# Front part of an encoder layer: a third rotation buffer, x loads one tile further ahead, another order of the first weight loads

### What is the reference?

```python
h = rms_norm(x, norm_pre_w[l])                # x: (8, 4096, 1024)
proj = h @ w_in[l]                            # 5648 columns
aq, ak, av, bqkv, ba, bb, mq, z = jnp.split(proj, pts, axis=-1)
aq = apply_axial_rope(rms_norm(aq.reshape(b, s, A_HEADS, HEAD_DIM), q_norm_w[l]), ang_row, ang_col)
ak = apply_axial_rope(rms_norm(ak.reshape(b, s, A_KV_HEADS, HEAD_DIM), k_norm_w[l]), ang_row, ang_col)
...
mix = jnp.concatenate([y_a, y_b, y_m], axis=-1) * jax.nn.silu(z)
x = x + rms_norm(mix @ w_out[l], norm_post_w[l])
```

### Which lines change?

- `ra` has a third buffer, laid over `wbf[1]`; L415 of unit u waits for the scalings of unit u-3. Before `wbf[1]` is cast at the end, POOL waits until all scalings are done.
- SP issues the load of each x tile one tile earlier. Its own wait, that the normal three tiles before has freed the buffer, stays.
- POOL issues the first weights ahead of npre and nw; the gate columns get a semaphore `f_wg` of their own, waited for just ahead of their cast, so that `f_par` counts two loads.

```diff
+        NR = 3
         ra = [T("ra%d" % i, [128, 4, 512], F32) for i in range(2)]
+        ra.append(wbf[1][:].rearrange("p k n -> p (k n)").bitcast(F32).rearrange("p (a n) -> p a n", a=4))
...
-            for t in range(NX, 6):
+            for t in range(NX, 7):
                 load_x(t)
...
-                t = tile_of(u) + 2
+                t = tile_of(u) + 3
...
+            pool.dma_start(out=wst[0][:], in_=w_in_v[:, :, 0:512]).then_inc(c.w_in_sem[0], 16)
             pool.dma_start(out=npre[:, :, 0], in_=c.npre_d).then_inc(f_par, 16)
             pool.dma_start(out=nw[:], in_=c.qkw_d).then_inc(f_par, 16)
-            pool.dma_start(out=wst[0][:], in_=w_in_v[:, :, 0:512]).then_inc(c.w_in_sem[0], 16)
             pool.dma_start(out=wst[1][:], in_=w_in_v[:, :, 512:1024]).then_inc(c.w_in_sem[1], 16)
-            pool.dma_start(out=wgf[:], in_=w_in_v[:, :, 3072:3088]).then_inc(f_par, 16)
-            pool.wait_ge(f_par, 48)
+            pool.dma_start(out=wgf[:], in_=w_in_v[:, :, 3072:3088]).then_inc(f_wg, 16)
+            pool.wait_ge(f_par, 32)
...
+            pool.wait_ge(f_wg, 16)
             pool.tensor_tensor(wg[:], wgf[:], npre[:].to_broadcast([128, 8, 16]), ALU.mult).then_inc(f_wv, 1)
...
             for i in range(2):
+                if i == 1:
+                    for k in range(2):
+                        pool.wait_ge(f_q[k], NU)
                 pool.wait_ge(c.w_in_sem[i], 32 + 16 * (1 - i))
...
-            dve.wait_ge(f_par, 48)
+            dve.wait_ge(f_par, 32)
...
-                b = u % 2
+                b = u % NR
...
-                if u >= 2:
-                    dve.wait_ge(f_q[0], u - 1)
-                    dve.wait_ge(f_q[1], u - 1)
+                if u >= NR:
+                    dve.wait_ge(f_q[0], u - NR + 1)
+                    dve.wait_ge(f_q[1], u - NR + 1)
```

More of the change, by code:

```diff
@@ L156, in stage_front @@
         f_par, f_wq, f_wv, f_rope = S("f_par"), S("f_wq"), S("f_wv"), [S("f_rope0"), S("f_rope1")]
+        f_wg = S("f_wg")
         f_mm, f_val, f_sum = S("f_mm"), S("f_val"), S("f_sum")
@@ L249, in scale_v @@
                     pool.wait_ge(q_out[u % 2], 32 * (u // 2))
-                pool.tensor_tensor(qst[u % 2][:, 1], ra[u % 2][:, 1], rs[u % 2][:], ALU.mult).then_inc(f_q[1], 1)
+                pool.tensor_tensor(qst[u % 2][:, 1], ra[u % NR][:, 1], rs[u % 2][:], ALU.mult).then_inc(f_q[1], 1)
             for u in range(NU):
-                b = u % 2
+                b = u % NR
                 pool.wait_ge(f_ra, 4 * (u + 1))
@@ L393, in scale_u @@
                     dve.wait_ge(q_out[u % 2], 32 * (u // 2))
-                dve.tensor_tensor(qst[u % 2][:, 0], ra[u % 2][:, 0], rs[u % 2][:], ALU.mult).then_inc(f_q[0], 1)
+                dve.tensor_tensor(qst[u % 2][:, 0], ra[u % NR][:, 0], rs[u % 2][:], ALU.mult).then_inc(f_q[0], 1)
             for t in range(4):
```

### What does the profiler show before the change?

One profiled execution on the slowest core, in us unless ns is written; L12 is line 12 of the kernel. 1 busy time (PEld: TensorE's weight loads), 2 busy tenths in 40 slices (PEclk: granted clock), 3 DMA queues, 4 the chain that ended last, 5 costly groups with the idle time before them and its releaser, 6 DMA issues. The chain is left out here.

```text
span 2935.7 us, 97295 instructions; the slowest of 8 cores (2895.9 to 2935.7 us)
## 1 busy us (share of the span) xinstructions
PE 2627.1 (89%) x36369; PEld 1738.1 (59%) x36478; DVE 1685.0 (57%) x2683; ACT 1736.1 (59%) x4052; POOL 1017.1 (35%) x960
## 2 busy tenths in 40 slices
PE   2777689997999859999999899999999999996998
PEld 1333444443444347777777677777777777773454
DVE  2565547734777525656555455666666666673444
ACT  2555469933444337777776666677777777761121
POOL 4555645414000023433343333434344444430000
PEclk9899889998999979999999999999999999997999
DMA  6544231124111262322322332232333332217984
GB/s 180 153 109 111 60 98 58 57 82 158 62 65 65 72 132 46 75 46 48 73 46 34 74 46 44 44 50 52 51 50 55 54 52 51 51 29 222 307 270 131
DMA packets 387044, 254.23 MB, mean 87 GB/s; under 512 B 256640, under 2 KB 358672, under 8 KB 386336
## 3 DMA queue, kind: packets, MB, share of 16 engines
q1 hardware_dynamic: 372608, 194.94, 29.2%
q0 software_dynamic: 13984, 53.07, 5.4%
HBM read 172.18 MB, written 75.76 MB: 84 GB/s over the span
## 5 line engine op out<-in xcount | busy, mean ns | idle before, releaser
L1499 ACT ACTIVATE sb_pT<-ps 128x384 bf16<-128x384 f32 (+1 forms) x2816 | 1135.3, 488 | 447.4 <-PE ps L1469 441.1
L1469 PE MATMUL ps<-sb_qt,sb_kT 128*128 128x384 bf16 (+1 forms) x2816 | 912.7, 326 | 46.0 <-DMA sb_vp<-v_s 23.1
L1486 PE MATMUL ps<-sb_vp,sb_pT 128*128 128x129 bf16 x8192 | 929.2, 222 | 12.8 <-issue 12.7
L1486 PEld LDWEIGHTS ps<-sb_vp,sb_pT 128*128 128x128 bf16 x8192 | 700.8, 98 | 189.7 <-issue 23.5
L1415 POOL TENSOR_TENSOR sb_Sp<-sb_St,sb_EDC 128x512 f32<-128x512 f32 x126 | 140.3, 1114 | 712.5 <-DVE sb_St L1226 712.5
L1469 PEld LDWEIGHTS ps<-sb_qt,sb_kT 128*128 128x128 bf16 x2816 | 275.6, 98 | 120.1 <-issue 62.9
L711 PE MATMUL ps<-sb_hT,sb_wbf 128*128 128x512 bf16 x1002 | 238.2, 382 | 15.4 <-POOL sb_wbf L520 13.8
L1199 DVE TENSOR_TENSOR sb_NI<-ps,sb_msk 128x256 f32<-128x256 f32 x256 | 108.4, 424 | 236.2 <-PE ps L1088 235.8
L1200 DVE COPY sb_W<-ps 128x768 f32<-128x768 f32 x256 | 242.4, 947 | 0.0
L1084 PE MATMUL ps<-sb_W 64*64 64x64 f32 x5120 | 193.4, 222 | 11.6 <-issue 10.7
L660 PE MATMUL ps<-sb_hT,sb_wbf 128*128 128x512 bf16 x753 | 181.5, 382 | 9.3 <-PEq L102 5.7
(11 more groups left out here) (208 smaller groups left out, 4239.9 us busy)
## 6 DMA issues: line engine op xcount, KB each, us to landing
sb_xt<-x SPq DMA_DIRECT2D x64, 512.0 KB, 5.2
sb_BQ<-bT_s SPq DMA_DIRECT2D x128, 192.0 KB, 6.6
sb_wst<-w_in POOLq DMA_DIRECT2D x11, 2048.0 KB, 12.4
szT_s<-sb_fst SPq DMA_DIRECT2D x128, 128.0 KB, 1.9
sb_EG<-grow_s SPq DMA_DIRECT2D x128, 128.0 KB, 5.1
sb_sz<-szT_s SPq DMA_DIRECT2D x32, 512.0 KB, 8.8
out<-sb_yt POOLq DMA_DIRECT2D x32, 512.0 KB, 7.3
bT_s<-sb_fst SPq DMA_DIRECT2D x96, 128.0 KB, 1.9
```

The lines of the kernel that those rows point to most:

```text
L1469: pe.matmul(ps[:, hh % 3, 0:w * 128], kT[:, g, n * 128:(n + 1) * 128], qt[b % 2][:, j * w * 128:(j + 1) * w * 128], start=True, stop=True) ...
L1486: i = pe.matmul(acc(j, a), pT[hh % NP][:, hs(a)], vp[:, kt, g, 0:129], start=(kt == 0 and a == 0), stop=(kt == NT - 1 and a == w - 1))
L1499: act.activation(out=pT[hh % NP][:, 0:w], in_=ps[:, hh % 3, 0:w], func=AF.Exp, scale=SCALE).then_inc(a_p, 1)
```

### What were the times without the change?

| | us |
|---|---|
| three runs | 2929.92, 2980.91 (median), 3169.02 |
| profiled execution, time | 2937.28 |
| its slowest core (core 6), span | 2935.7 |
| spans of the 8 cores | 2895.9 to 2935.7 |
| mean granted TensorE clock of the cores | 0.958 to 0.965 |

### What did the forecast say?

The first part was taken to wait on a chain between DVE's L415 and POOL's scaling, no engine being full. From 2937.3 us: loop -79.7, start -12.3, given back +4, total -88, forecast 2849 us; range 2828 to 2890.

### Faster or slower?

New time over old: 0.9649, so faster.

The changed kernel took 2833.3 us in the median of four runs (2827.0 to 3000.6), the kernel before 2957.4 in four beside it. The ratio of the times is **0.9649 [0.9615, 0.9683]** (in brackets the 95% interval), some 103 us. Executions in which the cores of one die ran at a lower clock than the others are left out of every ratio here.

The account below looks back on a forecast made before the run.

Parts of the forecast that it names:

- Two rings: First part (`stage_front`): DVE's L415 and POOL's scaling hold each other, mean 7.59 us a unit; ACT's x wait the next ring.
- The signs named ahead: New profile: first cast near 28 us, third cast group near 50, units 5.5 apart, x wait mostly gone, PE over 45 of 50.
- rivals 1 to 3: Loop, DVE waiting at POOL's port: 6.5, 7.0 or 8.4 us a unit; 2881, 2897 or 2952 us; chances 0.12, 0.11, 0.04.
- port allowance: Loop: 0.4 us a unit added for DVE beside POOL, one POOL instruction of 1.26 missed in every third unit.
- forecast 5.5 us a unit: Loop: period of one pair of output chunks for 512 tokens while x is normalised, 32 periods; before, mean 7.59.
- the floor: Loop: shortest period about 5.1 us a unit, from the DVE ring's 5.05 and PE's 5.2, a little high.
- rival 2: Port, hard: a normal finding POOL busy waits until POOL rests; mean 7.0 us a unit, total 2897 us, chance 0.11.
- The last five units: End of the loop, without x: 5.0 us a unit, PE's 5.2 less the transposes and a little lost; before 7.06.
- Start: Before unit 2: first cast at 28.4 instead of 39.29, third cast group 8.5 us sooner, further 3.8 at unit 2; -12.3 us.
- further 3.8: Start: unit 2's L415 no longer stands from its first square's end, 71.86, until 75.72 for L250; 3.8 us gained.
- Given back: Units 3 to 5: the two 2 MB loads behind the casts slow the x loads; 4 us lost (0 to 8).
- Its worth is inside the 5.5: Loop: loading x one tile further ahead removes ACT's wait, otherwise the next ring; no separate gain counted.

### Why was the prediction right, and where its size was off?

**Direction, mechanism, range.** The forecast of 2849 stands against an execution of 2836.95; the range held it. Two rings stood in the first part, the edits cut both, and PE is what is late next, with DVE's ring of 4.97 right behind it. The signs named ahead came, except that units are 5.0 and not 5.5 us apart: L422 waits for ACT's square, not POOL (8.0 us in 20 times); ACT's x wait fell to 3.4 us; PE works 49.58 of 50 at full clock; the normal in steady units takes 0.74 (0.737 to 1.080 from 101.6 to 222.2), where rivals 1 to 3 had it wait:

```profile
L390 DVE TENSOR_SCALAR sb_hb<-sb_xt,sb_ss x20: 737/744/1080, 101.6 to 222.2; 128x1024 bf16<-128x1024 f32 x20
```

**The mis-sized term is the 0.4 us of port allowance**, in "forecast 5.5 us a unit". On core 3, 32 periods took 163.7 us, or 159.8 without the stall at unit 3: 4.99 each, where the floor had been put at 5.05 to 5.1. Forecast were 32 x 5.5 = 176, so the term is 16.2 us too large. The port does cost something: from 100 to 222 us the scaling L401 takes 1.16 in the median, where its shortest is 0.68, and POOL's L259 and L260 take 1.64 and 1.72. But the unit from which the floor was read held just these already (1.43, 1.64 and 1.71 in the earlier trace rows). The allowance was for one POOL instruction more, missed in every third unit, and that did not come: of 20 normals 15 found POOL at rest, and the other five lost 0.06 to 0.34 us. The prediction had POOL's margin, 0.37, as the reason against rival 2, and could have taken it against its own 0.4 as well; in the unit shown it is 0.26.

**The last five units** took 4.58, forecast 5.0: PE's 5.2 less the transposes' 0.61 is 4.59, and "a little lost" was not lost. That is 2.1 us.

**Start.** -11.2 on unit 2, forecast -12.3. The third cast group at 50.67 was set by the queue as said (the forecast has 50.3, though its own terms, 38.6 + 11.4, give 50.0). Too large was the "further 3.8", which starts at the square of unit 2 and leaves out the scaling of unit 0 that stands ahead of L415 on DVE. In the kernel before it ended at 73.21, so that only 2.5 us of the wait for `L250` could go:

```profile
71.94 1.27 DVE L394 TENSOR_TENSOR sb_qst<-sb_ra,sb_rs 128x512 bf16<-128x512 f32 x1 [10.09 <-POOL sb_ra L256]
```

From the values to unit 2 it was 9.0 us before and is 6.4 now, on each of the eight cores: 2.6. The median of unit 2 over the cores moved by -12.4, since the third group came 9.6 us sooner there (forecast 8.5); that this is so near to -12.3 is chance. The first cast came at 29.78 on this core, not 28.4, as the small load `nw` landed behind the weights; with the small loads ahead the first part is as long.

**Given back.** 3.9 us (unit 3 to 4 in 8.9), forecast 4. The price was right, its path only in part: the prediction spoke of x loads. ACT did wait 3.41 us for one, and `rs` was ready at 76.82, but the store of q held the scaling until 78.01. Core 2 waited for no x and has the stall all the same (3.29 us for the store).

**x.** "Its worth is inside the 5.5" was right: 71 of 107 us go if this edit is left out. The prediction named no number for it. That does not make it the largest part: x and start alone, -7.2 and -9.4, suggest that still more goes without the third buffer, which was not run.

The sums agree: -11.2 - 98.0 + 3.9 = -105.3 to unit 39, core 3 after against core 6 before; behind it core 3 takes 5.0 us longer than core 6 did (2584.3, 2579.3), which makes the -100.3 between the two executions. So the total misses by 12 us where the loop alone misses by 18.3: the start's 1.1 and the later part's 5.0 went the other way. That the total came nearer than its largest term is luck.

**Open.** Why four of eight cores wait for x again when PE has less to do; whether the start with k and v second differs from the changed one; what the third buffer is worth beside the other two edits; why a normal is now and then held over several POOL instructions.

### What carries over to other kernels?

Where two rings have nearly the same period (a mean unit of 7.67 us with both, 7.36 and 7.51 with one of them cut, units 2 to 34), cutting one shows little (-27 and -7 us), and cutting both shows all (-107 with the start): before an edit is judged by itself, work out the period of each ring in the unit. Then take the floor as the forecast unless a row shows an allowance that the floor does not hold already. Two engines that meet at a port need not lose time in every instruction: here POOL ends ahead of most normals, by 0.26 us before L422 in the unit shown. A stall that goes with a transfer moves with the transfer: split in two it cost about twice.

### What did the runs show of the hardware that was not expected?

Behind a 2 MB load on POOL's queue a load of a few KB takes as long as it: `nw` landed 21.1 us after its issue, with the 2 MB ahead of it landing 20.0 after its own. With the small loads ahead it landed 6.9 us after its issue, in the kernel before. And beside a POOL that does not rest the median normal loses less than one POOL instruction (0.84 us), while single ones are held over a whole row of them (5.73 us over four); no run here shows what decides.
